# Early f32 weight loads on SyncE's queue with casts on the engines, joint mask tables, and a new order of small TensorE units

### What is the reference?

```python
h = rmsnorm(x, norm_g)
q, k, v, g_attn, u_conv, g_conv, q_cross, g_cross, merge = split(h @ w_in)
a = sliding_window_attention(q, k, v, pos, sinks)      # window 128, ALiBi, sinks, 8 q heads, 2 kv heads
y_attn = (a * silu(g_attn)) @ w_o_attn
c = conformer_conv(u_conv, ...)                        # GLU, depthwise conv 31, layernorm, silu
y_conv = (c * silu(g_conv)) @ w_pw + b_pw
m = memory_cross_attention(q_cross, rmsnorm(mem), w_mem_kv)
y_cross = (m * silu(g_cross)) @ w_o_cross
gates = sigmoid(merge)
merged = gates[0] * y_attn + gates[1] * y_conv + gates[2] * y_cross
out = rmsnorm(x + merged @ w_out)
```

### Which lines change?

Five things. (1) w_k, w_q, w_v and w_ga are loaded as f32 on SyncE's queue (w_k ahead of the tokens, w_q, w_v, the halo and w_ga behind those of group 0, then group 1 without a wait) and are cast by ScalarE (k, q1 to q3, v, ga0, ga1), VectorE (q0) and GpSimd (ga2, ga3). (2) The three mask tables are built together, 384 columns at a time. (3) The halo's sums of squares stand behind the four q projections, and its normalised tokens are made on GpSimd, four chunks in one product. (4) The sums of squares of groups 2 and 3 and of the memory move to the end of the group before; the first gate unit of a group stands ahead of the next scores, and gate units use another bank. (5) The last stores are issued by ScalarE and SyncE, not by GpSimd.

```diff
-    bias_prev = A.alloc([2, 512], BF)
-    bias_cur = A.alloc([2, 512], BF)
-    bias_halo = A.alloc([2, 512], BF)
+    bias_tables = A.alloc([3, 1024], BF)
...
+    w_k_f = A.view(hT_off + 3 * SLAB, [KC, 128], F32)
+    w_v_f = A.view(hT_off + 3 * SLAB + 4096, [KC, 128], F32)
+    w_q_f = A.view(gC_off, [4, KC, 128], F32)
+    w_ga_f = A.view(gX_off, [4, KC, 128], F32)
+    xgh = A.view(hT_off + 2 * SLAB + 2048, [KC, HALO], F32)
... TensorE
-                    e.wait_ge(S("w_q%d" % c), 16)
+                    e.wait_ge(S("cast_q%d" % c), 1)
...
-                project(("ga", tg, c), (5, 6, 7, 6)[c], "sga", 4 * tg + c + 1, w_ga, c, hT[tg])
-                turn[0] = 1
+                project(("ga", tg, c), (5, 6, 7, 4)[c], "sga", 4 * tg + c + 1, w_ga, c, hT[tg])
+                turn[0] = 0
...
-            warm(48)
+            warm(34)
             raw_k_and_stats(0, 6, 0)
             raw_q(0, 0, 7)
             raw_q(0, 1, 1)
-            halo_stats(0)
             raw_q(0, 2, 2)
             raw_q(0, 3, 3)
+            halo_stats(0)
             v_unit(0, 4)
             halo_unit(5)
...
             attend(3)
+            stats_unit(2, 6)
             scores(4)
-            v_unit(1, 6)
+            v_unit(1, 7)
...
                 if bl == 0:
-                    if B == 4:
-                        scores(5)
-                        stats_unit(2, 7)
-                        ga_unit(1, 0)
-                    elif B == 8:
-                        stats_unit(3, side())
-                        scores(9)
-                        ga_unit(2, 0)
-                    else:
-                        mem_stats()
-                        ga_unit(3, 0)
-                        scores(13)
+                    ga_unit(tg, 0)
+                    scores(B + 1)
                     for c in range(1, 4):
                         ga_unit(tg, c)
...
                         attend(B)
+                        if B == 7:
+                            stats_unit(3, side())
+                        else:
+                            mem_stats()
                         scores(B + 1)
... ScalarE
+            def cast(name, out, in_):
+                e.wait_ge(S("w_" + name), 16)
+                act(out, in_, AF.Identity).then_inc(S("cast_" + name), 1)
...
+            cast("k", w_k, w_k_f)
             for p in range(len(pieces[0])):
                 piece_squares(0, p)
...
             rstd_of(("ss", 0), rstd[0][:, 0:TG], TG, 0)
+            for c in range(1, 4):
+                cast("q%d" % c, w_q[:, c], w_q_f[:, c])
+            cast("v", w_v, w_v_f)
             e.wait_ge(S("xh"), 16)
             act(sqh, xh, AF.Square).then_inc(S("sqh"), 1)
             rstd_of("ssh", rstd[0][:, TG:TG + HALO], HALO, 1)
+            cast("ga0", w_ga[:, 0], w_ga_f[:, 0])
+            cast("ga1", w_ga[:, 1], w_ga_f[:, 1])
             exps(0)
... VectorE
+            def table_columns(j):
+                dm = dtmp[2]
+                c0, c1 = j * 128, 512 + j * 128
+                ts(bias_tables[:, :, c0:c0 + 128], dm, -8.0 * SLOPES[j], ALU.mult)
+                ts(bias_tables[0:64, :, c1:c1 + 128], dm[64:128], -8.0 * SLOPES[4 + j], ALU.mult)
+                return ts(bias_tables[64:128, :, c1:c1 + 128], dm[0:64], -8.0 * SLOPES[4 + j], ALU.mult)
...
-            build_bias(bias_prev, 128, 257, False)
+            distances()
+            table_columns(0)
             raw(0, 0)
-            build_bias(bias_cur, 128, 258, False)
+            table_columns(1)
             for p in range(1, len(pieces[0])):
                 raw(0, p)
-            build_bias(bias_halo, 0, 256, True)
+            table_columns(2)
+            table_columns(3).then_inc(S("bias"), 1)
+            e.wait_ge(S("w_q0"), 16)
+            e.tensor_copy(out=w_q[:, 0], in_=w_q_f[:, 0]).then_inc(S("cast_q0"), 1)
...
                 if B == 13:
-                    take(("mk", 0), kmT[:, 0, :], bank(banks.place["mk", 0][0], 0, 256), "kmT")
+                    for hd in range(2):
+                        take(("mk", hd), kmT[:, hd, :], bank(banks.place["mk", hd][0], 0, 256), "kmT")
... GpSimd
-            e.wait_ge(S("x0_1"), 16)
-            for c in range(4):
-                load("w_q%d" % c, w_q[:, c], win_d[0][:, c])
-            load("w_v", w_v, wv_d)
-            for c in range(4):
-                load("w_ga%d" % c, w_ga[:, c], win_d[1][:, c])
+            e.wait_ge(S("xh"), 16)
...
+            for p in range(2):
+                tt(hTh[:, 4 * p:4 * p + 4, :], xgh[:, 4 * p:4 * p + 4, :],
+                   rstd[0][:, TG:TG + HALO].unsqueeze(1).to_broadcast([128, 4, HALO]), ALU.mult).then_inc(S("hh"), 1)
+            for c in range(2, 4):
+                e.wait_ge(S("w_ga%d" % c), 16)
+                e.tensor_copy(out=w_ga[:, c], in_=w_ga_f[:, c]).then_inc(S("cast_ga%d" % c), 1)
... SyncE
             e.dma_start(out=consts, in_=consts_d).then_inc(S("consts"), 16)
+            e.dma_start(out=w_k_f, in_=wk_d).then_inc(S("w_k"), 16)
             x_load(0)
-            e.wait_ge(S("x0_4"), 16)
+            for c in range(4):
+                e.dma_start(out=w_q_f[:, c], in_=win_d[0][:, c]).then_inc(S("w_q%d" % c), 16)
+            e.dma_start(out=w_v_f, in_=wv_d).then_inc(S("w_v"), 16)
             e.dma_start(out=xh, in_=xh_d).then_inc(S("xh"), 16)
-            e.wait_ge(S("bias"), 3)
-            e.wait_ge(S("w_ga0"), 16)
+            for c in range(4):
+                e.dma_start(out=w_ga_f[:, c], in_=win_d[1][:, c]).then_inc(S("w_ga%d" % c), 16)
             x_load(1)
```

More of the change, by code:

```diff
@@ L251, in build_program @@
     rm = rstd[0][:, 0:256]
-    A.cur = R0 + XS + 20480
-    posf = A.alloc([NPOS], F32)
-    dtmp = [A.alloc([128], F32) for _ in range(4)]
+    w_k_f = A.view(hT_off + 3 * SLAB, [KC, 128], F32)
[3 more added lines that the diff above has]
+    xgh = A.view(hT_off + 2 * SLAB + 2048, [KC, HALO], F32)
+    posf = A.view(gA_off, [NPOS], F32)
+    dtmp = [A.view(gA_off + 1088 + s * 1536, [3, 128], F32) for s in range(4)]
     pieces = [[(0, 2), (2, 4), (4, 6), (6, 7), (7, 8)]] + [[(0, 2), (2, 4), (4, 6), (6, 8)]] * 3
@@ L288, in merge_banks @@
     def merge_banks(n):
-        return ((6, 7), (0, 1), (6, 5))[n] if n < 3 else (n % 3, 3 + n % 3)
+        return ((6, 7), (0, 1), (4, 5))[n] if n < 3 else (n % 3, 3 + n % 3)
     def z_banks(t):
@@ L339, in raw_k_and_stats @@
                     if bi == 0 and kc == 0:
-                        e.wait_ge(S("w_k"), 16)
+                        e.wait_ge(S("cast_k"), 1)
                     k = e.matmul(bank(kb), lhsT=w_k[:, kc, :], rhs=xg[:, kc, :], start=kc == 0, stop=kc == KC - 1)
@@ L363, in v_unit @@
                 if tg == 0:
-                    e.wait_ge(S("w_v"), 16)
+                    e.wait_ge(S("cast_v"), 1)
                 if tg < 2:
@@ L383, in halo_unit @@
                 for kc in range(KC):
-                    e.wait_ge(S("hh"), kc + 1)
+                    e.wait_ge(S("hh"), kc // 4 + 1)
                     e.matmul(bank(b, 0, 128), lhsT=w_k[:, kc, :], rhs=hTh[:, kc, :], start=kc == 0, stop=kc == KC - 1)
@@ L395, in ga_unit @@
                 if tg == 0:
-                    e.wait_ge(S("w_ga%d" % c), 16)
-                project(("ga", tg, c), (5, 6, 7, 6)[c], "sga", 4 * tg + c + 1, w_ga, c, hT[tg])
-                turn[0] = 1
+                    e.wait_ge(S("cast_ga%d" % c), 1)
+                project(("ga", tg, c), (5, 6, 7, 4)[c], "sga", 4 * tg + c + 1, w_ga, c, hT[tg])
+                turn[0] = 0
             def scores(B):
@@ L403, in scores @@
                     e.wait_ge(S("ident"), 1)
-                    e.wait_ge(S("bias"), 3)
+                    e.wait_ge(S("bias"), 1)
                     e.wait_ge(S("khalo"), 1)
@@ L409, in scores @@
                 for kcb in range(2):
-                    table = bias_cur if kcb == 1 else (bias_halo if B == 0 else bias_prev)
+                    t = 1 if kcb == 1 else (2 if B == 0 else 0)
                     for g in range(2):
@@ L417, in scores @@
                             e.matmul(bank(2 * kcb + g)[o:o + 64, :], lhsT=ident[r:r + 64, r:r + 64],
-                                     rhs=table[r:r + 64, g, :], start=True, stop=False, tile_position=(r, o))
+                                     rhs=bias_tables[r:r + 64, t, g * 512:(g + 1) * 512], start=True, stop=False,
+                                     tile_position=(r, o))
                 for kcb in range(2):
@@ L888, in _ @@
             exps(3)
+            e.wait_ge(S("hh"), 2)
             piece_squares(2, 0)
@@ L894, in _ @@
             inverse(3)
+            e.wait_ge(S("q"), 8)
+            rstd_of(("ss", 2), rstd[0][:, 0:TG], TG, 3)
             exps(4)
@@ L899, in _ @@
                 n = tg + 1
[L900 to L915, removed]
+                if B > 4 and bl > 0:
                     inverse(B - 1)
-                    if bl < 3:
-                        exps(B + 1)
+                if bl < 3:
+                    exps(B + 1)
                 if bl == 0:
@@ L928, in _ @@
```

(68 more changed lines are left out.)

### What does the profiler show before the change?

One profiled execution on the slowest core, in us unless ns is written; L12 is line 12 of the kernel. 1 busy time (PEld: TensorE's weight loads), 2 busy tenths in 40 slices (PEclk: granted clock), 3 DMA queues, 4 the chain that ended last, 5 costly groups with the idle time before them and its releaser, 6 DMA issues.

```text
span 685.2 us, 11222 instructions; the slowest of 8 cores (680.8 to 685.2 us)
## 1 busy us (share of the span) xinstructions
PE 644.8 (94%) x3663; PEld 289.6 (42%) x3663; DVE 322.4 (47%) x527; ACT 305.1 (45%) x514; POOL 84.6 (12%) x121
## 2 busy tenths in 40 slices
PE   5887799988999999999998999999999999999994
PEld 4332443444444443443443444444444444444442
DVE  7834565545325453654443433344433444444445
ACT  3148677674236474677767222222222222222224
POOL 4010000040000000002000221121122122122210
PEclk8789999999999999999999999999999999999998
DMA  8978320820844233308990840201013000411113
GB/s 176 184 213 119 94 92 0 134 54 1 164 117 103 58 74 81 81 1 140 169 173 12 118 68 1 93 31 46 17 41 144 32 32 31 155 62 62 56 44 147
DMA packets 25768, 58.56 MB, mean 85 GB/s; under 512 B 3376, under 2 KB 15792, under 8 KB 23792
## 3 DMA queue, kind: packets, MB, share of 16 engines
q0 software_dynamic: 9424, 28.05, 22.8%
q1 hardware_dynamic: 16288, 29.79, 14.9%
HBM read 62.09 MB, written 8.39 MB: 103 GB/s over the span
## 4 chain that ended last, share of the span: by engine, by line
PE 82%; ACT 6%; DVE 4%; issue 3%; DMA 3%; SPq 0%; DVEq 0%; ACTq 0%; POOLq 0%
PE psum L317 49%; PE psum L564 12%; PE psum L586 8%; ACT arena L726 5%; PE psum L503 4%; DVE arena L1008 2%; DMA arena<-xh 2%; DMA arena<-xm 2%; DVE arena L1016 1%; PE psum L370 1%; PE psum L534 1%; PE psum L417 1%; PE psum L423 1%; ACT L726 1%; PE psum L543 1%
## 5 line engine op out<-in xcount | busy, mean ns | idle before, releaser
L317 PE MATMUL psum<-arena 128*128 128x512 bf16 x1664 | 387.2, 382 | 6.3 <-ACT arena L726 3.6
L317 PEld LDWEIGHTS psum<-arena 128*128 128x128 bf16 x1664 | 161.3, 99 | 212.2 <-issue 27.0
L726 ACT ACTIVATE arena<-psum 128x512 bf16<-128x512 f32 (+1 forms) x260 | 146.3, 593 | 207.2 <-PE psum L317 177.6
L1008 DVE TENSOR_TENSOR arena<-psum,arena 128x512 f32<-128x512 f32 (+2 forms) x143 | 106.4, 747 | 150.6 <-PE psum L564 61.1
L726 ACT ACTIVATE arena<-arena 128x512 f32<-128x512 f32 (+6 forms) x152 | 96.0, 642 | 112.2 <-DVE arena L1008 96.3
L1008 DVE TENSOR_TENSOR arena<-arena 128x512 f32<-128x512 f32 (+3 forms) x103 | 64.9, 636 | 87.1 <-ACT arena L726 78.2
L564 PE MATMUL psum<-arena 128*128 128x512 bf16 x384 | 98.5, 379 | 0.0
L1379 POOL TENSOR_TENSOR arena<-arena 128x512 f32<-128x512 f32 (+3 forms) x55 | 56.5, 1031 | 161.4 <-DVE arena L1016 159.2
L1016 DVE SCALAR_TENSOR_TENSOR arena<-psum,arena 128x512 f32<-128x512 f32 (+2 forms) x52 | 37.0, 712 | 52.8 <-PE psum L564 45.1
L726 ACT ACTIVATE arena<-psum,arena 128x512 bf16<-128x512 f32 (+4 forms) x58 | 35.6, 646 | 52.6 <-PE psum L503 33.2
L586 PE MATMUL psum<-arena 128*128 128x512 bf16 x256 | 57.4, 379 | 0.0
(11 more groups left out here) (70 smaller groups left out, 216.6 us busy)
## 6 DMA issues: line engine op xcount, KB each, us to landing
arena<-win POOLq DMA_DIRECT2D x11, 1024.0 KB, 15.6
arena<-xtok SPq DMA_DIRECT2D x16, 512.0 KB, 5.1
arena<-xm SPq DMA_DIRECT2D x15, 512.0 KB, 9.7
arena<-arena SPq DMA_DIRECT2D x96, 67.5 KB, 2.0
out<-arena POOLq DMA_DIRECT2D x12, 512.0 KB, 3.0
arena<-wo POOLq DMA_DIRECT2D x3, 1024.0 KB, 27.5
arena<-arena SPq DMA_DIRECT2D x32, 67.4 KB, 2.1
arena<-win POOLq DMA_DIRECT2D x8, 256.0 KB, 13.2
```

The costliest lines, as they stand in the source:

```text
L317: ins = e.matmul(bank(b), lhsT=w[:, c, kc, :], rhs=src[:, kc, :], start=kc == 0, stop=kc == KC - 1)
L726: return e.activation(out=out, in_=in_, func=func, **kw)
L1008: return e.tensor_tensor(out=out, in0=in0, in1=in1, op=op)
```

### How fast was the old version?

| what | value |
|---|---|
| median of three runs | 686.51 us (685.31 to 686.89) |
| the profiled execution: time, span | 686.75 us, 685.2 us |
| TensorE busy | 644.8 us (94%) |
| VectorE, ScalarE, GpSimd busy | 322.4, 305.1, 84.6 us |
| chain that ended last | TensorE 82%, ScalarE 6%, VectorE 4%, issue 3%, DMA 3% |

### What did the forecast say?

TensorE was taken to bound the kernel nearly everywhere, except the first 40 us (late operands, partly reduced clock). Gains of 6, 1.7, 2 and under 1 us, together 10, less 1 us, gave 677.5 us, range 671.5 to 682.5.

### What happened to the run time?

The edit saved 1.2% of the run time.

The changed kernel takes 677.93 us (median of 4 runs, 677.41 to 678.43) against 685.91 us on the same chip: ratio 0.9884, 95% interval 0.9864 to 0.9903, 8.0 us less. The profiled execution took 678.43 us with a span of 676.9 us. A few executions beside and in the experiments ran with half of the cores at a lower clock and took 716 to 795 us; all medians, ratios and means leave them out.

A forecast was written before the change was run, and what follows sets the result against it.

The forecast's parts named there:

- first scores 6 us earlier: Head of the kernel: first scores at about 31 us instead of 37.30 us, moving the whole rest 6 us earlier.
- the landing: Early loads: 5.98 MB on one queue at 267 GB/s, so the halo lands at about 24 us, before at 25.4.
- GpSimd's part: Between the halo's landing and the first scores: 1 us added for the two wide GpSimd products.
- The casts: Head: casts on ScalarE, VectorE and GpSimd fit into idle time; the shorter table build pays for VectorE's part.
- Sums of squares in the wait ahead of group 1's scores: Behind the head: group 2's sums, some 1.9 us, move into the 3.0 us wait; 1.7 us counted as gain.
- Waits between the groups: Behind the head: waits for gates (2.0 us) and memory keys (1.7 us) go in part; 2 us counted.
- The last store: End of the kernel: the last store leaves GpSimd, a gain of under 1 us.
- The 1 us taken off for late gate weights: Deduction of 1 us from the total gain, since gate weights and their casts come close behind.
- The way to the other side: Early loads: SyncE's queue gives only 175 GB/s, halo at 35.7 us, about 689 us total; slower by over 0.2%: 0.08.

### Why the time was right and its main step was wrong

The time was forecast at 677.5 us and came out at 677.93 us. The way there was mostly another one: a gain of 6 us that did not come was made up by terms that were too small or left out. That the total fits so well is luck.

**Main cause of the outcome.** The 8.0 us come from the places behind the head. With the head (early loads, casts, mask tables, halo path) put back to the old one and all else changed, the kernel took 678.03 us, the same. With only the order of units between the groups put back it took 683.47 us, 5.5 us more; with only the merge's bank and the last stores put back 681.65 us, 3.7 us more. The two add up to 9.2 us, 1.2 us over the total; the intervals of the ratios are 1.0 to 1.3 us to either side, so nothing is to be read into the excess.

**The step that failed: first scores 6 us earlier.** They started at 35.8 us in the mean of the cores before and after. The forecast was a landing of the halo at 24 us and 6.8 us from there to the first scores at 31 us, 1 us of it for GpSimd. Measured are 24.6 us and 11.2 us.
- The smaller error is the landing, forecast with 267 GB/s from the start, 1.4 us earlier than before. On the profiled core all queues together moved 170 GB/s in the first 10 us, and only then 312 to 319 GB/s. With w_q and w_v ahead of it in the queue, the halo landed half a microsecond earlier in the mean (24.6 against 25.1 us), and on the profiled core no earlier.
- The main error is GpSimd's part, put at 1 us for the two wide products. Eight products with the norm's gain stand ahead of them, mostly 0.6 us each on the profiled core and 5.79 us in all, and the wide ones take 2.49 us: 8.3 us, where VectorE took 2.2 us for the same halo before. TensorE waited 3.9 us for them there. With the halo's tokens given back to VectorE, the first scores started 2.2 us earlier and the mean span of the cores was 4.0 us shorter; the slowest core gained less, and the kernel took 676.46 us. On the three cores where no cast of GpSimd's fell into VectorE's products, the first scores started 6.9 us behind the landing, against the forecast's 6.8 us.
- The casts were to fit into idle time. VectorE's cast of q0 did not: on the profiled core TensorE stood 1.85 us for it ahead of the q projections (up to 3.1 us on the others). There the longer wait for GpSimd behind them covers it.

So the new head could have paid: with the halo on VectorE the mean span of the cores is 3.0 us below that with the old head (671.1 against 674.1 us). Which of its loads, casts and tables bring that isn't shown.

**Sums of squares in the wait ahead of group 1's scores: right.** 1.89 us of them stand in a wait that was 2.9 us; 1.7 us were counted. The value projection behind the wait also ran in 1.95 us at a granted clock of 1.00, instead of 3.19 us at 0.58 behind the wait, which the forecast didn't count.

**Waits between the groups: right in size, partly wrong in kind.** 2 us of 3.7 us (2.0 for gates, 1.7 for memory keys) were counted. The waits of TensorE for ScalarE were not saved but moved, 2.0 against 2.2 us. Those for VectorE's copies went, 3.0 us with the order of units put back: 1.6 us at the memory keys, as forecast, and 1.4 us ahead of the first scores of groups 2 and 3, which the forecast didn't count. With the sums of squares the stage shrank by 4.4 us in the mean, against 3.7 us forecast.

**The merge's third gate bank was left out.** Its matmul stood 1.64 to 1.85 us for ScalarE, which loaded a table ahead of the first sigmoid, because it shared a bank with the first gate; with a bank of its own the wait is gone. The stage from the end of attention to the last matmul shrank by 1.8 us, and with the bank and the stores put back it grew by 2.1 us.

**The last store: put at under 1 us, is about 1.4 us.** From TensorE's last matmul to the end of the span it is 7.0 us in the mean of the cores, and 8.4 us with GpSimd's store put back. Before it was 8.8 us; where the other 0.4 us come from isn't shown.

**The 1 us taken off for late gate weights.** With the old head the stage behind the first scores is 1.0 us shorter (36.9 against 37.9 us), so the size fits. The reason given for it doesn't show: on the profiled core TensorE has no wait for a gate weight's cast.

**The way to the other side did not happen.** SyncE's queue alone was to give 175 GB/s throughout; on the profiled core it gave 312 GB/s and more after the first 10 us.

### What carries over to other kernels?

When work moves to an idle engine, count every instruction that the new place needs, also the small ones that build a second operand, and price them on that engine: ten GpSimd instructions made an 8.3 us chain that TensorE waited for, with the engine 13% busy over the span. Find small independent matmul units to put into the waits that another engine ends: here they paid for themselves, and again by the clock of the work behind them. Look at the mean of the cores beside the slowest one: it showed 4.0 us where the time showed 1.5. A right total proves no term of it; putting back one part at a time can.

### What did the runs show of the hardware?

- GpSimd and VectorE in each other's way: with the halo's products on VectorE, eight of them (128x128, two inputs from SBUF) took 2.19 us where no GpSimd instruction fell into them (three cores), 2.97 us where one cast did (one core), and 3.75 to 3.83 us where two casts of 1.04 to 1.24 us did (four cores); the longest of the eight took 1.12 to 1.21 us with casts instead of 0.35 us without. The Trainium skill, in SBUF — State Buffer, Who interferes with whom, says that a VectorE instruction with two SBUF inputs and a GpSimd instruction that reads SBUF exclude each other and the later one stands until the first is through. These cores agree with it.
- GpSimd at small shapes: a 128x128 f32 product with a column took 0.60 us (median of the eight on five cores; 0.70 to 0.79 us on the other three), the longest of the eight 0.8 to 1.7 us; VectorE's product of the same shape with two factors took 0.35 us. The Trainium skill, in GPSIMD Engine Reference, 4.1 Engine selection, puts GpSimd at about half of VectorE's rate for two inputs and at roughly line rate for one. At this small shape GpSimd's product with one input took 1.7 times as long as VectorE's with two, so the measurement decides; VectorE's time for the same one-input product isn't shown. Why some of the eight were longer isn't shown either.
- TensorE's clock: on the profiled core of the changed kernel the granted clock is 1.00 from 27 to 33 us and 0.50, the lower of its two levels (1.2 and 2.4 GHz), from 33 to 40 us, after 3.4 us, up to 33.26 us, in which TensorE waited for GpSimd. The 31 gate matmuls recorded from 42.9 us on took 8.71 us; on core 1 before, 32 of them took 9.02 us from 42.1 us on, so this is no price of the wait for GpSimd alone. With the halo on VectorE, the 15 us from 35 us on show 0.81 on the core whose scores started first (core 5) against 0.67 on the slowest (core 3).
